# Two pairs of 128x256 tiles at a layer boundary turned by VectorE's stream transposes in place of TensorE

## The diff under test

The last pair of x1's column tiles is turned by VectorE into `x1T`, 32x32 blocks at a time, between the input products of earlier pairs; high and low part are then made from `x1T`. The first pair of gated units is turned by VectorE straight into `u_pad`, so ScalarE's copy for it falls away; ScalarE's first taps of that pair stand two weight slices later in its program. Sixteen transposes are added for either pair, each of 32 partitions by 128 elements.

```diff
+X1_TURNS = ((0,), (1,), (2, 3))
+        x1T = at("x1T", B + 4 * KB, [P, 2, SEQ])
 # TensorE
-                if h + 2 < SLICES:
+                if h + 2 < SLICES - 1:
                     input_T(1, h + 2)
-                    if s == (9 if first else 11):
-                        conv_input_pair(2 * i, 0, first)
+                    if s == 11 and not first:
+                        conv_input_pair(2 * i, 0)
 # ScalarE
-            input_high(1, 7, V_PRE1)
+            act.wait_ge(x1_turned, 4)
+            for c in range(2):
+                t = 2 * (SLICES - 1) + c
+                last = nc.scalar.activation(xT_hi[:, t], x1T[:, c], ACT.Copy, scale=vec[:, V_PRE1 + t:V_PRE1 + t + 1])
+            last.then_inc(xhi_ready, 1)
             def first_taps(e):
-                act.wait_ge(agT_done, e + 1)
                 if e == 0:
                     act.wait_ge(pad_set, 1)
-                for c in range(2):
-                    last = nc.scalar.activation(u_pad[:, 2 * e + c, PAD:UW], X[0][:, c * SEQ:(c + 1) * SEQ], ACT.Copy)
-                last.then_inc(upad_ready, 1)
-                act.wait_ge(upad_ready, e + 1)
+                    act.wait_ge(pair0_turned, 4)
+                    act.sem_inc(upad_ready, 1)
+                else:
+                    act.wait_ge(agT_done, e)
+                    for c in range(2):
+                        last = nc.scalar.activation(u_pad[:, 2 * e + c, PAD:UW], X[0][:, c * SEQ:(c + 1) * SEQ], ACT.Copy)
+                    last.then_inc(upad_ready, 1)
+                    act.wait_ge(upad_ready, e + 1)
-                if at == (5 if e == 0 else 7):
+                if at == 7:
                     first_taps(e)
 # VectorE
+            def turn_pair(dst, row, a, done):
+                for b in range(4):
+                    last = nc.vector.transpose(
+                        dst[b * BLK:(b + 1) * BLK].rearrange("p h (m c) -> p m h c", m=MT)
+                        [:, :, :, a * BLK:(a + 1) * BLK],
+                        row[a * BLK:(a + 1) * BLK].rearrange("p m (h c) -> p m h c", h=2)
+                        [:, :, :, b * BLK:(b + 1) * BLK])
+                last.then_inc(done, 1)
-            for h in range(RING, SLICES):
-                input_low(1, h, V_PRE1)
             for m in range(MT):
                 dve.wait_ge(x1_ready[m], SLICES)
+            for h in range(RING, SLICES - 1):
+                for a in X1_TURNS[h - RING]:
+                    turn_pair(x1T, xrow[:, :, (SLICES - 1) * SEQ:D], a, x1_turned)
+                input_low(1, h, V_PRE1)
+            dve.wait_ge(xhi_ready, units(SLICES - 1, 1))
+            for c in range(2):
+                t = 2 * (SLICES - 1) + c
+                last = nc.vector.scalar_tensor_tensor(
+                    out=xT_lo[:, t], in0=x1T[:, c], scalar=vec[:, V_PRE1 + t:V_PRE1 + t + 1],
+                    in1=xT_hi[:, t].bitcast(f32), op0=ALU.mult, op1=ALU.subtract)
+            last.then_inc(xlo_ready, 1)
-                if e >= 2:
-                    dve.wait_ge(agT_done, e - 1)
+                if e > 2:
+                    dve.wait_ge(agT_done, e - 2)
             rows_biased(0)
             glu(0)
+            dve.wait_ge(glu_ready, 1)
+            for a in range(4):
+                turn_pair(u_pad[:, 0:2, PAD:UW], ag_row[:, 0, :, 0:SEQ], a, pair0_turned)
```

More of the change, by code:

```diff
@@ L232, in build @@
         agT_done = sem("agT_done")
+        x1_turned = sem("x1_turned")
+        pair0_turned = sem("pair0_turned")
         sig_ready = sem("sig_ready")
@@ L684, in _, with conv_input_pair @@
                 slice_products(S_AG, 0, 16, h, xT_hi, xT_lo)
-                if h + 2 < SLICES:
+                if h + 2 < SLICES - 1:
                     input_T(1, h + 2)
-            def conv_input_pair(h, buf, first):
+            def conv_input_pair(h, buf):
                 pe.wait_ge(glu_ready, h + 1)
-                if not first:
-                    pe.wait_ge(upad_ready, h)
+                pe.wait_ge(upad_ready, h)
                 pair_T(ag_row[:, buf], X[0], 0).then_inc(agT_done, 1)
@@ L704, in two_blocks @@
                     if s == 3 and not first:
-                        conv_input_pair(2 * i - 1, 1, False)
-                    if s == (9 if first else 11):
-                        conv_input_pair(2 * i, 0, first)
+                        conv_input_pair(2 * i - 1, 1)
+                    if s == 11 and not first:
+                        conv_input_pair(2 * i, 0)
             two_blocks(0, True)
@@ L748, in _ @@
                 if s == 3:
-                    conv_input_pair(2 * NG - 1, 1, False)
+                    conv_input_pair(2 * NG - 1, 1)
                 if s in ROWS_AT:
```

## The computation

```python
def conformer_mixer(hn, w_in, b_in, w_dw, b_dw, ln_g, ln_b, w_out, b_out):
    proj = hn @ w_in                                   # 2048 -> 3 * 2048
    ab = proj[..., :2 * CONV_WIDTH] + b_in
    z = proj[..., 2 * CONV_WIDTH:]
    a, g = jnp.split(ab, 2, axis=-1)
    u = a * jax.nn.sigmoid(g)
    u = lax.conv_general_dilated(u, w_dw[:, None, :], window_strides=(1,),
        padding=((CONV_K - 1, 0),), feature_group_count=CONV_WIDTH, ...) + b_dw   # 31 taps
    u = jax.nn.silu(layer_norm(u, ln_g, ln_b))
    return (u * jax.nn.silu(z)) @ w_out + b_out

for i in range(2):
    hn = rms_norm(x, pre_norm_g[i])
    y = mixer_i(hn)                                    # attention, then conformer
    x = x + rms_norm(y, post_norm_g[i])
```

## The kernel as it stood

| what | value |
|---|---|
| median of three runs | 840.01 us |
| the profiled execution's own time | 840.96 us |
| its span in the trace | 839.2 us |
| mean granted TensorE clock | 0.997 |
| TensorE (PE) busy | 829.8 us, 99% |
| VectorE (DVE) busy | 713.0 us, 85% |
| ScalarE (ACT) busy | 426.3 us, 51% |
| GpSimd (POOL) busy | 343.1 us, 41% |

### Its profile

How to read it: one execution, slowest core, us unless ns; L and a number is a source line. 1 busy time by engine, 2 the same in 40 slices (tenths; PEclk the granted TensorE clock), 3 DMA queues, 4 the chain that set the end, 5 groups by cost and what they waited for, 6 DMA issues and landing times.

```text
span 839.2 us, 10950 instructions
## 1 busy us (share of the span) xinstructions
PE 829.8 (99%) x3807; PEld 687.6 (82%) x3807; DVE 713.0 (85%) x1234; ACT 426.3 (51%) x589; POOL 343.1 (41%) x173
## 2 busy tenths in 40 slices
PE   9999999999999999999999999999999999999996
PEld 6888888888888888888888888888888888888885
DVE  5688799988999799979847649999999999898655
ACT  6744535455444734454446574444545454575542
POOL 0343005500441004500000198888888878894001
PEclk9999999999999999999999999999999999999998
DMA  9956656656567555756455485556555646566522
GB/s 316 318 157 202 193 150 177 195 181 196 154 176 224 171 178 153 219 175 243 171 195 197 150 285 192 182 195 200 182 172 198 200 151 201 196 215 246 196 100 100
DMA packets 97945, 161.62 MB, mean 193 GB/s; under 512 B 3348, under 2 KB 38772, under 8 KB 97396
## 3 DMA queue, kind: packets, MB, share of 16 engines
q1 hardware_dynamic: 97572, 160.87, 59.3%
q10 hardware_dynamic: 336, 0.28, 0.1%
HBM read 159.04 MB, written 2.10 MB: 192 GB/s over the span
## 4 chain that ended last, share of the span: by engine, by line
PE 98%; DMA 0%; DVE 0%; ACT 0%; issue 0%; DVEq 0%; POOL 0%; SPq 0%
PE acc L459 29%; PE acc L460 29%; PE acc L461 29%; PE X L469 1%; PE acc L444 1%; PE acc L446 1%; PE acc L445 1%; PE X L459 1%; PE X L460 1%; PE X L461 1%; PE acc L525 1%; PE acc L540 1%; DMA xrow<-in_x 0%; PE acc L779 0%; PE acc L778 0%; PE acc L777 0%
## 5 line engine op out<-in xcount | busy, mean ns | idle before, releaser
L806 ACT ACTIVATE w_hi<-raw 128x1024 fp32r<-128x1024 f32 x282 | 298.6, 1060 | 339.3 <-PE acc L461 326.5
L459 PE MATMUL acc<-w_hi,xT_hi 128*128 128x512 f32 x864 | 339.1, 392 | 0.0
L461 PE MATMUL acc<-w_hi,xT_lo 128*128 128x512 f32 x864 | 336.9, 390 | 0.0
L460 PE MATMUL acc<-w_lo,xT_hi 128*128 128x512 f32 x864 | 336.7, 390 | 0.0
L1112 DVE TENSOR_TENSOR w_lo<-raw,w_hi 128x1024 fp32r<-128x1024 f32 x180 | 242.2, 1362 | 69.6 <-ACT w_hi L806 67.2
L1609 POOL TENSOR_TENSOR w_lo<-raw,w_hi 128x1024 fp32r<-128x1024 f32 x102 | 248.4, 2443 | 45.1 <-ACT w_hi L806 45.0
L461 PEld LDWEIGHTS acc<-w_hi,xT_lo 128*128 128x128 f32 x864 | 162.3, 188 | 33.9
L459 PEld LDWEIGHTS acc<-w_hi,xT_hi 128*128 128x128 f32 x864 | 162.4, 188 | 33.2 <-DVE xT_lo L1131 0.3
L460 PEld LDWEIGHTS acc<-w_lo,xT_hi 128*128 128x128 f32 x864 | 162.4, 188 | 32.7
L1402 DVE SCALAR_TENSOR_TENSOR X<-u_pad,taps,X 128x256 f32<-128x256 f32 x464 | 183.7, 478 | 3.5 <-ACT X L1019 3.5
L1572 POOL TENSOR_TENSOR small<-small 128x1 f32<-128x1 f32 (+1 forms) x7 | 4.3, 618 | 221.5 <-DVE small L1329 122.9
(11 more groups left out here) (165 smaller groups left out, 800.4 us busy)
## 6 DMA issues: line engine op xcount, KB each, us to landing
raw<-in_w_in SPq DMA_DIRECT2D x78, 1024.0 KB, 5.3
raw<-in_w_in SPq DMA_DIRECT2D x66, 512.0 KB, 4.5
raw<-in_w_out SPq DMA_DIRECT2D x32, 1024.0 KB, 5.1
gpost<-in_post_g SPq DMA_DIRECT2D x2, 1024.0 KB, 5.7
brow<-in_b_in SPq DMA_DIRECT2D x1, 2048.0 KB, 10.4
out<-xrow SPq DMA_DIRECT2D x6, 256.0 KB, 2.8
xrow<-in_x SPq DMA_DIRECT2D x4, 256.0 KB, 5.9
raw<-in_w_in SPq DMA_DIRECT2D x4, 256.0 KB, 4.5
```

Of the source, the lines that this page charges most:

```text
L459: nc.tensor.matmul(a, hi[:, k, rows], w_hi[:, slot, i], start=(k == 0), stop=False)
L460: nc.tensor.matmul(a, hi[:, k, rows], w_lo[:, slot, i], start=False, stop=False)
L461: last = nc.tensor.matmul(a, lo[:, k, rows], w_hi[:, slot, i], start=False, stop=(k == KT - 1 or n == pause))
L806: nc.scalar.activation(w_hi[:, slot], raw[:, u % LOADS, 2 * half:2 * half + 2], ACT.Copy).then_inc(hi_ready[slot], 1)
```

## Timing with the edit

Change in run time: +0.59%.

The changed kernel takes 845.17 us (median of 6 runs, 844.34 to 845.68), against 839.95 us before (6 runs): 5.2 us slower, a ratio of 1.0059 with a 95% interval of 1.0048 to 1.0069. The profiled execution took 845.68 us, and its span is 843.8 us.

The account below looks back on a forecast made before the run. TensorE was taken to set the time: 0.88 us gained against a 2.2 to 4.1 us stand, net 1.3 to 3.2 slower; 844.4 us if VectorE won nothing back, part expected back, so 842.2 us, range 840.9 to 844.5.

Parts of the forecast that it names:

- 0.88 us is gained directly: On TensorE: two pairs of 128-wide turns leave it, at 0.44 us a pair, so 0.88 us is saved.
- I expect no stand there: x1's transposes on VectorE, 218 to 436 ns each, fall into its 1.4 to 2.3 us waits between input products.
- The late start of the convolution: First taps behind ScalarE's later split: VectorE starts convolution near 508.2, not 503.76; TensorE stands 2.2 to 4.1 us.
- I expect part of it back: At later pairs VectorE regains time in shorter gate products: 842.2 us, instead of 844.4 us with nothing won back.
- What a stand costs beyond its length: No term for it: TensorE's stand entered by its length alone, as in 840.0 - 0.88 + 2.2 = 841.3 us.

## Afterwards

### Why the prediction was wrong

The forecast was 842.2 us, between 840.9 and 844.5; the kernel took 845.17. The direction was right, and one of the two causes; two terms of the sum were missing, a stand for x1's last pair and the slow clock behind a stand.

The main cause of the measured 5.2 us is that TensorE, which had no wait there before, stands twice: 2.1 us for x1's last low part, which now reads both operands from SBUF and takes 4.25 us instead of 0.88, and 2.3 us for a gate product, which is late because ScalarE's first taps were moved behind a later weight split. In the traced execution it then runs for some 3.6 us at 1.2 GHz behind the second stand, which costs another 1.6 us. The two turns that it was spared give back 0.88.

- "0.88 us is gained directly", the two turns that leave TensorE: nothing speaks against it, but it is not shown. With only x1's last pair turned by VectorE, and written to PSUM so that its low part was not held up, the kernel took 839.69 us against 840.2, where 0.44 was to be gained; the interval of the ratio (0.9985 to 1.0004) is too wide to prove it.
- "I expect no stand there", said of x1's last pair, whose transposes were to fall into VectorE's waits: **this is the step that failed**. The transposes did fit, at 304 ns each. But the work behind them changed too: the last low part, an operation with two tensor operands, had read one from PSUM, and now reads both from SBUF, while GpSimd makes low parts of the weights back to back. It took 4.25 us for two, where the pair ahead of it took 0.88, and TensorE stood 2.1 us for it. With only this pair turned by VectorE, the kernel took 842.22 us; with the transposes written to PSUM instead, in the same order, the low part took 0.88 and the kernel 839.69. The Trainium skill, page "SBUF — State Buffer", section "Who interferes with whom", says that a VectorE instruction with two SBUF inputs contends with a GpSimd instruction that reads SBUF, and that this contention is an exclusive lock, in which the order of issue decides who blocks; this trace agrees: the two operations began inside a GpSimd split of 2.40 and one of 2.54 us, and each ended 0.28 us behind the end of that split. No run took GpSimd's work away. The diff had `in0=x1T` in it, and that should have been read as a change of where an operand lies.
- The late start of the convolution, because the first taps stand behind a later split: right, and the larger part: with only the gated pair turned by VectorE the kernel took 3.3 us more than before, with only x1's last pair 2.0. The convolution was forecast 4.5 us late; with only the gated pair turned by VectorE, it began at 508.70 instead of 503.76. The gate product was to end between 530.0 and 531.8 and TensorE to stand 2.2 to 4.1 us; it ended at 530.5 and TensorE stood 2.3. With the first taps one slice earlier and nothing else changed, that kernel fell from 843.5 to 840.25 us, and the stand from 2.3 to 0.6.
- "I expect part of it back", said of the lateness at later pairs: right, and more. In the changed kernel no later turn waits at all. The gate products at 551.56 and 595.59 took 0.68 us each, where the first products before the change took up to 2.68, so VectorE caught up: it began the second of the eight gate products 6.1 us later than before, and the sixth 2.0. The sixth, which before ended 0.14 us ahead of TensorE's turn, took 2.51 us and still did not stop TensorE, which by then was 4.8 us late itself. By this step alone the time would have been 840.0 - 0.88 + 2.3, about 841.4 us.
- What a stand costs beyond its length: missing. The sum took 2.3 us of standing as 2.3 us lost. The granted clock, 1.00 up to the second stand, was 0.66 over the 5 us behind it, and nine matmuls took 3.65 us instead of 2.05.

Put right: -0.88 + 2.10 + 2.33 + 1.6 + 0.5 for the first instructions behind each stand = 5.65 us, against 5.73 in the traced execution, the slowest of six. With both causes taken away and VectorE still turning both pairs, the kernel took 840.32 us against 839.8 before, no difference that can be measured: 0.7 us of the second stand is left, since the first taps now wait for the gated pair's transposes (5.1 us), and it takes back most of the gain.

### What to carry to other kernels

When a change moves a tile from PSUM to SBUF, go through every later reader of that tile: here an operation on VectorE took 4.25 us instead of 0.88 once both its operands lay in SBUF beside a busy GpSimd, and the transposes' own cost said nothing of it. When work is taken from the engine that sets the time and given to another, find the first place where that engine waits for the other one, and read the slack there (here 1.26 us) before counting the gain (0.88 us). A stand of an engine that is always busy may cost more than its length (here 1.6 us more, in some executions).

### What the runs showed of the hardware

A stand of TensorE of 2.1 or 2.3 us was followed, in four traces, by a stretch at half the clock that cost some 1.6 us, while stands of 0.6 and 0.7 us, in one trace each, were not. Where two stands came in one execution, the clock fell behind the second and not behind the first; in the other three traces it fell behind the only one. With only x1's last pair turned by VectorE, the mean clock and the time of ten executions point to a slow stretch in four and to none in six. Which stand is hit thus isn't settled by the length alone, and no run here shows what settles it.

VectorE's stream transposes of 32x128 in float32, with one SBUF operand, took 289 to 307 ns beside a GpSimd that worked without a gap, and 314 to 332 ns into PSUM, while an operation with two SBUF operands beside the same GpSimd work took 1.75 and 2.58 us instead of 0.48.
